# A hybrid encoder layer on eight cores: mixers and feed-forward parts apart, with transposing DMAs

## The edit

The blocks first all go through the mixer. It stores the residual rows (float32) and the rows normalized for the feed-forward part (bf16) in device memory. Attention of block b+1 now runs between the mixer's units of block b (gates, branches, output projection, convolution input). Then ten feed-forward stages follow, of 1024 tokens each, with their own layout of SBUF and eight PSUM banks; each loads the normalized rows with two transposing DMAs, and the down projection is one chain of 22 matmuls per bank. Mixer inputs from block 4 on are turned by a transposing DMA from SBUF to SBUF, a tile of 128 tokens at a time; blocks 0 to 3 are still turned by TensorE. The casts of the feed-forward weights are spread over the mixers. The convolution's result shares a buffer with its input, the exponentials have three buffers and are multiplied in place, and the mixer input has three buffers instead of two.

```diff
-NG0, NG1 = 6, 5
-NF = 2 * (NG0 + NG1)
-KC0 = {0: (0, 6, 12), 1: (12, 17, 22)}
+NG = 11
+NF = 2 * NG
+KD = (0, 8, 15, 22)
 KVW = [("win", 1), ("win", 2), ("win", 3), ("win", 5)]
 EARLY = [(0, 2), (0, 3)] + [(b, i) for b in (1, 2, 3) for i in range(4)]
 NE = 10
...
     def w_ffn(self):
-        out = []
-        for ph in range(2):
-            out += [("wfi", ph * NG0 + gi) for gi in range((NG0, NG1)[ph])]
-            out += [("wfd", ph, n, s) for n in range(2) for s in range(2)]
-        return out
+        return [("wfi", g) for g in range(NG)] + [("wfd", n, s) for n in range(2) for s in range(3)]
+
+    def w_front(self, b):
+        out = [("win", 0)] if b < self.NB else []
+        return out + ([("win", 1), ("win", 2)] if b < self.NB else [])
 
     def w_mixer(self, b):
         out = [("win", 4), ("wbr", 0), ("win", 6), ("win", 7), ("wbr", 1), ("win", 8), ("win", 9)]
-        if 1 < b < self.NB:
-            out += [("win", 0)]
-        out += [("wout", 0), ("wout", 1)]
-        if 1 < b < self.NB:
-            out += KVW
-        return out
+        z, wout = [("win", 3), ("win", 5)], [("wout", 0), ("wout", 1)]
+        if b == self.NB:
+            return out + wout
+        return out + (z + wout if b == self.NB - 1 else wout + z)
 
     def weights_in_order(self):
-        wseq = [("win", 1), ("win", 2), ("win", 0), ("win", 3), ("win", 5)] + [("win", 0)] + KVW + self.w_mixer(1)
-        for b in range(2, self.NB + 1):
-            wseq = wseq + self.w_mixer(b) + self.w_ffn()
-        return wseq + self.w_ffn()
+        wseq = [("win", 1), ("win", 2), ("win", 0), ("win", 3), ("win", 5)]
+        for b in range(1, self.NB + 1):
+            wseq = wseq + self.w_front(b) + self.w_mixer(b)
+        for s in range(self.NB // 2):
+            wseq = wseq + self.w_ffn()
+        return wseq
 
     def cast_upto(self, n):
...
-        self.cast_upto(NSLOT + 1 + (self.turns // 6 if self.turns < 48 else 2 + self.turns // 8))
+        n = self.turns
+        self.cast_upto(NSLOT + 1 + n // 6 if n < 48 else 14 + max(0, (n - 100) // 30))
...
+            if n == 1:
+                self.norm_tile("f", b, i, 2)
+                self.later(1, lambda: self.put("x1out", b, i))
+                self.later(3, lambda: self.put("fxout", b, i))
+                if b < self.NB:
+                    self.later(10, lambda: self.put("xw", b + 1, i))
...
+    def ffn_units(self, s):
         ws, units = {}, []
 
-        def in_unit(ph, gi, jj, u):
-            if jj == 0 and u == 0:
-                ws["fi"] = self.wnext(("wfi", ph * NG0 + gi))
-            jl = gi * 2 + jj
+        def in_unit(g, jj, h, u):
+            if jj == 0 and h == 0 and u == 0:
+                ws["fi"] = self.wnext(("wfi", g))
+            j = g * 2 + jj
             if u == 0:
                 ws["s"] = self.silus
                 self.silus += 1
-            t = self.unit(ws["fi"], ("fi", b, ph, jl, u), ws["s"], self.count.get("mx", 0), self.last_cg, self.last_y)
+            t = self.unit(ws["fi"], ("fi", s, j, h, u), ws["s"], self.count.get("mx", 0), self.last_cg)
             if u == 1:
-                self.at["silu", ws["s"]] = self.last_up = t
-
-        def dn_unit(ph, n, s, i):
-            if i == 0:
-                ws["fd"] = self.wnext(("wfd", ph, n, s))
-                if s == 0:
-                    ws["bk"] = [self.turn() for _ in range(4)]
-            t = ws["bk"][i]
-            if s == 0:
-                if i == 3:
-                    self.group_done[ws["fd"]] = ("half", self.bump("half"))
-            else:
-                self.group_done[ws["fd"]] = ("bank", t)
-                self.at["dn", b, ph, n, i] = t
-            self.put("dn", b, ph, n, s, i, t, ws["fd"])
-            if s == 1 and ph == 1 and n == 1:
-                self.square("y", b, i)
+                self.at["silu", ws["s"]] = t
+
+        def dn_unit(n, r):
+            if r == 0:
+                for k in range(3):
+                    ws[k] = self.wnext(("wfd", n, k), keep=k)
+            t = self.turn()
+            self.at["dn", s, n, r] = t
+            last = r == 7
+            if last:
+                for k in range(2):
+                    self.group_done[ws[k]] = ("half", self.bump("half"))
+                self.group_done[ws[2]] = ("bank", t)
+            self.put("dn", s, n, r, t, ws[0], last)
+            if n == 1:
+                self.square("y", s, r)
 
                 def out():
-                    self.scale("y", b, i)
-                    self.put("store", b, i)
-                    if 1 < b < self.NB:
-                        self.load_xw(b + 1, i)
+                    self.scale("y", s, r)
+                    self.put("store", s, r)
                 self.later(2, out)
 
-        for ph in range(2):
-            for gi in range((NG0, NG1)[ph]):
-                for jj in range(2):
+        for g in range(NG):
+            for jj in range(2):
+                for h in range(2):
                     for u in range(2):
-                        units.append((8, lambda ph=ph, gi=gi, jj=jj, u=u: in_unit(ph, gi, jj, u)))
-            for n in range(2):
-                for s in range(2):
-                    for i in range(4):
-                        units.append((KC0[ph][s + 1] - KC0[ph][s], lambda ph=ph, n=n, s=s, i=i: dn_unit(ph, n, s, i)))
+                        units.append(lambda g=g, jj=jj, h=h, u=u: in_unit(g, jj, h, u))
+        for n in range(2):
+            for r in range(8):
+                units.append(lambda n=n, r=r: dn_unit(n, r))
         return units
...
+    def turned(self, b):
+        return [(0.64 + 0.1 * i, lambda i=i: self.put("xt", b, i)) for i in self.pre_tiles(b)]
...
-        self.weave(self.q_units(2), self.trs(3))
-        self.weave(self.kv_units((3,)), self.attn_chunks(2, (0, 1), behind=2), behind=2)
-        self.weave(self.z_units((3,)), self.attn_chunks(2, (2, 3), behind=2), behind=2)
-        self.weave(self.bg_units(1) + self.merge_units(1), [],
-                   extras=[(0.3, lambda: self.put("consts", ("gffn", "gfin")))] + self.slow_load(0.02, 4, 0) + self.slow_norm(0.5, 4, 0) + self.slow_load(0.72, 4, 1))
-        self.put("move")
-        self.guest = False
-        self.weave(self.wout_units(1), [],
-                   extras=self.conv_extras(2) + self.slow_norm(0.3, 4, 1) + [(0.3 + 0.23 * i, lambda i=i: self.put("spill", i)) for i in range(4)])
-        for b in range(2, NB + 1):
-            nt = b + 2
+        for b in range(1, NB + 1):
             if b < NB:
-                self.weave(self.bg_units(b) + self.merge_units(b), [], extras=() if b > 2 else (
-                    [(0.45 + 0.1 * i, lambda i=i: self.load_xw(2, i)) for i in range(4)] + self.slow_load(0.02, 4, 2) + self.slow_norm(0.5, 4, 2) + self.slow_load(0.72, 4, 3)))
-                self.weave(self.q_units(b + 1) + self.wout_units(b), self.trs(nt), lead=0.2 if b == 2 else 0.0,
-                           extras=self.slow_norm(0.0, 4, 3) if b == 2 else ())
-                self.weave(self.kv_units((nt,)) + self.z_units((nt,)), [self.norm2_tr(b, i) for i in range(4)],
-                           lead=0.35 if b == 2 else 0.25)
-                self.weave(self.ffn_units(b), self.attn_chunks(b + 1), extras=self.conv_extras(b + 1) + self.pre_extras(nt + 1))
-                self.casting = False
+                self.weave(self.q_units(b + 1) + self.kv_units((b + 2,)), self.trs(b + 2), until=0.33 if b < NB - 1 else 0.5,
+                           extras=self.conv_extras(b) if b > 1 else ())
+                units, extras = self.bg_units(b) + self.merge_units(b), self.pre_extras(b + 3) + self.turned(b + 3)
+                if b == 1:
+                    extras = extras + [(0.2, lambda: self.put("consts", ("gffn",)))]
+                if b < NB - 1:
+                    units = units + self.wout_units(b) + self.z_units((b + 2,))
+                else:
+                    units = units + self.z_units((b + 2,)) + self.wout_units(b)
+                    extras = extras + self.conv_late(b + 1)
+                self.weave(units, self.attn_chunks(b + 1), extras=extras)
             else:
-                self.put("unspill")
-                self.weave(self.bg_units(b) + self.merge_units(b), [],
-                           extras=[(0.64 + 0.1 * i, lambda i=i: self.norm_tile("f", 1, i)) for i in range(4)])
-                self.weave(self.wout_units(b), [self.norm2_tr(1, i) for i in range(4)], until=0.5)
-                self.weave(self.ffn_units(1), [self.norm2_tr(b, i) for i in range(4)], lead=0.08, until=0.3)
-                self.weave(self.ffn_units(b), [])
+                self.weave(self.bg_units(b), [])
+                self.put("fxload", 0)
+                self.weave(self.merge_units(b), [])
+                self.put("gfin")
+                self.weave(self.wout_units(b), [])
+            self.casting = False
+        for s in range(NB // 2):
+            units = self.ffn_units(s)
+            for k, f in enumerate(units):
```

(187 more changed lines are left out.)

276 lines of the change are left out of this document (107 added, 169 removed).

## What the kernel has to compute

```python
def mixer(xn, w_in, b_gate, rpb, conv_w, w_attn_branch, w_conv_branch, w_out):
    proj = jnp.einsum('bld,de->ble', xn, w_in)
...
    q, k, v, u, bg, cg, gl = jnp.split(proj, splits, axis=-1)
    a = neighbourhood_attention(q, k, v, rpb)                           # (B, L, D_ATTN)
    c = bg * short_conv(cg * u, conv_w)                                 # (B, L, D_CONV)
    gates = jax.nn.sigmoid(gl + b_gate)                                 # (B, L, 2*D_MODEL)
    g_a, g_c = jnp.split(gates, 2, axis=-1)
    merged = g_a * jnp.einsum('ble,ed->bld', a, w_attn_branch) + g_c * jnp.einsum('ble,ed->bld', c, w_conv_branch)
    return jnp.einsum('bld,de->ble', merged, w_out)
...
        x = x + mixer(rms_norm(x, norm_mix_g[i]), ...)
        x = x + swiglu(rms_norm(x, norm_ffn_g[i]), w_ffn_in[i], w_ffn_down[i])
    return rms_norm(x, norm_final_g)
```

## Where the time went without the edit

| | before |
|---|---|
| median of 3 runs | 4747.74 us (4742.8 to 4747.92) |
| profiled execution, its own time | 4750.27 us |
| its span in the profile, slowest core | 4748.7 us |
| TensorE matmul busy | 4592.6 us, 97% |
| VectorE busy | 2259.5 us, 48% |
| ScalarE busy | 1373.7 us, 29% |
| GpSimd busy | 542.0 us, 11% |
| bytes moved by DMA | 813.25 MB, mean 171 GB/s |
| chain of work that ended last | TensorE 92%, DMA 3%, issue 2%, VectorE 1%, ScalarE 1% |

### One profiled run, no edit

One profiled execution on the slowest core, in us unless ns is written; L12 is line 12 of the kernel. 1 busy time (PEld: TensorE's weight loads), 2 busy tenths in 40 slices (PEclk: granted clock), 3 DMA queues, 4 the chain that ended last, 5 costly groups with the idle time before them and its releaser, 6 DMA issues.

```text
span 4748.7 us, 73649 instructions; the slowest of 8 cores (4732.6 to 4748.7 us)
## 1 busy us (share of the span) xinstructions
PE 4592.6 (97%) x25786; PEld 2273.3 (48%) x26296; DVE 2259.5 (48%) x3602; ACT 1373.7 (29%) x2123; POOL 542.0 (11%) x888
## 2 busy tenths in 40 slices
PE   6879899999999999999999999999999999999998
PEld 3434344545454545454545454444444444545443
DVE  5434444445454545454545454545454544445443
ACT  5322232322322233232323232222223232222211
POOL 2000101010101010101010101011110101010200
PEclk9999999999999999999999999999999999999999
DMA  9999745454545454545454545445454545454543
GB/s 217 175 226 196 199 149 178 162 169 167 185 151 176 161 184 144 191 141 191 142 198 145 191 144 187 162 174 176 155 173 158 191 149 175 160 173 163 189 160 125
DMA packets 165461, 813.25 MB, mean 171 GB/s; under 512 B 15984, under 2 KB 47344, under 8 KB 100976
## 3 DMA queue, kind: packets, MB, share of 16 engines
q1 hardware_dynamic: 101952, 662.21, 41.6%
q0 software_dynamic: 63152, 146.29, 12.6%
HBM read 790.09 MB, written 76.02 MB: 182 GB/s over the span
## 4 chain that ended last, share of the span: by engine, by line
PE 92%; DMA 3%; issue 2%; DVE 1%; another core or an unknown queue 1%; ACT 1%; POOL 0%; SPq 0%; DVEq 0%; POOLq 0%; ACTq 0%
PE ps L892 70%; PE ps L993 15%; PE ps L1010 3%; PE ps L1025 2%; PE ps L928 2%; DMA sb_ring<-s_win 1%; DMA sb_xin<-x 1%; DMA sb_cT<-x 1%; DMA sb_ring<-s_wout 1%; DMA y<-sb_xw 0%; ACT sb_pexp L1118 0%; DVE sb_er L1160 0%; ACT sb_tmp L1058 0%; POOL sb_st L858 0%
## 5 line engine op out<-in xcount | busy, mean ns | idle before, releaser
L892 PE MATMUL ps<-sb_mx,sb_ring 128*128 128x512 bf16 x6489 | 1473.9, 379 | 10.5
L892 PE MATMUL ps<-sb_xnT,sb_ring 128*128 128x512 bf16 (+1 forms) x5963 | 1348.1, 378 | 35.1 <-DMA sb_ring<-s_win 20.1
L892 PEld LDWEIGHTS ps<-sb_mx,sb_ring 128*128 128x128 bf16 x6688 | 651.9, 98 | 724.4 <-issue 3.8
L892 PEld LDWEIGHTS ps<-sb_xnT,sb_ring 128*128 128x128 bf16 x6112 | 590.1, 98 | 726.7 <-issue 49.2
L993 PE MATMUL ps<-sb_ring,sb_hT 128*128 128x512 bf16 x3426 | 775.7, 379 | 4.9
L1111 ACT ACTIVATE sb_tmp<-ps 128x512 f32<-128x512 f32 x440 | 262.6, 597 | 948.8 <-PE ps L892 948.6
L993 PEld LDWEIGHTS ps<-sb_ring,sb_hT 128*128 128x128 bf16 x3520 | 340.4, 98 | 380.7
L1254 DVE SCALAR_TENSOR_TENSOR sb_tmp<-sb_tmp,ps 128x512 f32<-128x512 f32 x440 | 302.6, 688 | 458.2 <-ACT sb_tmp L1111 457.5
L1229 DVE SCALAR_TENSOR_TENSOR sb_tmp<-sb_tmp,ps 128x512 f32<-128x512 f32 x320 | 219.8, 688 | 586.4 <-PE ps L892 577.0
L1101 ACT ACTIVATE sb_tmp<-ps,sb_bg 128x512 f32<-128x512 f32 x320 | 219.1, 687 | 679.6 <-PE ps L892 613.9
L854 POOL TENSOR_SCALAR sb_st<-sb_st 128x1 f32<-128x1 f32 x244 | 53.6, 220 | 3117.2 <-ACT sb_xntm L1058 2327.3
(11 more groups left out here) (113 smaller groups left out, 3086.4 us busy)
## 6 DMA issues: line engine op xcount, KB each, us to landing
sb_ring<-s_wfi SPq DMA_DIRECT2D x220, 1024.0 KB, 5.7
sb_ring<-s_win SPq DMA_DIRECT2D x195, 1024.0 KB, 6.8
sb_ring<-s_wfd SPq DMA_DIRECT2D x80, 768.0 KB, 5.0
sb_ring<-s_wfd SPq DMA_DIRECT2D x80, 640.0 KB, 4.5
sb_ring<-s_wbr SPq DMA_DIRECT2D x40, 1024.0 KB, 7.9
sb_ring<-s_wout SPq DMA_DIRECT2D x40, 1024.0 KB, 8.8
y<-sb_xw POOLq DMA_DIRECT2D x76, 512.0 KB, 8.2
sb_xw<-x POOLq DMA_DIRECT2D x72, 512.0 KB, 6.6
```

The source lines that it names most:

```text
L892: ins = handle.matmul(out_ap, l, m, start=(start and k == 0), stop=(stop and k == n - 1), skip_group_check=not (start and stop))
```

## On the chip

Run time went up by 4.2%.

| | before | after |
|---|---|---|
| ratio to before, 95% interval | 1 | 1.0425, 1.041 to 1.0439 |
| time that this ratio gives | 4747 us | about 4949 us |
| profiled execution, its own time | 4750.27 us | 4952.06 us |
| its span in the profile | 4748.7 us | 4950.5 us |
| TensorE matmul busy | 4592.6 us, 97% | 4636.8 us, 94% |

The kernel became 4.2% slower, about 202 us. The ratios compare executions in which both dies took about the same time; the median over all executions of the changed kernel, 5065 us, has others in it.

What follows compares the result with a forecast made beforehand. The prediction took TensorE to bound the kernel nearly everywhere. From 4748 us it took 95 for chunks and 30 for early idle time and added 35 for waits and the stages' meeting: 4658 us, range 4605 to 4735 us.

Steps and rivals of the forecast that it cites:

- New waits in the mixer: In the mixer blocks, with attention woven into the mixer alone: 1.5 us a block of new waits allowed, 30 us.
- near half loaded: In the mixer blocks: ScalarE and VectorE, shared by exponentials, gates and branches, both stay near half loaded.
- Attention packed closer: In a mixer block: exponentials come about 5 us apart, where between feed-forward units it was 7.
- twenty exponentials at 1022 ns: In a mixer block's attention: some twenty exponentials of 1022 ns each, sharing ScalarE and VectorE with gates and branches.
- Transposing DMAs as the strongest way to a slower kernel: On the SyncE queue: weights queue behind slow transposing DMAs, keys wait; 9 us a block, 180 us, 4833 us; slower overall 0.09.
- 95 us from 1200 removed chunks: On TensorE: 1200 of 1312 turned 128x128 chunks for the two norms go, 79 ns each, saving 95 us.
- 124 us of work: A mixer block on TensorE: 448 wide matmuls of 227 ns, 102 us, and some 22 us of attention.
- 30 us from fewer casts at the start: Between 150 and 600 us: spreading feed-forward weight casts over the mixers saves half of 63 us idle, about 30 us.
- Weights shared by two blocks bring nothing directly: In the feed-forward part: weights are loaded once for two blocks, but their transfers were hidden, so nothing is gained directly.
- 5 us where the stages meet: Where the stages meet: 5 us of added time allowed.

## Looking back

### Why the prediction was wrong

The prediction was 4658 us with 88% for faster; the kernel took about 4949 us. **The main cause of the outcome is the order of the work inside the mixer blocks, which makes TensorE wait and run part of the time at half clock: a mixer block took 127.9 us where the kernel before needed 114.9 us, 208 us over 16 blocks.** With the convolution's input projections moved ahead of the output projection and the weighted values issued one score tile (a group of four score matmuls) later, and nothing else changed, the kernel took 0.9953 of the time before (interval 0.9911 to 0.9995), 224 us less than the changed kernel.

- *New waits in the mixer: 1.5 us a block, 30 us in all.* This is the step that failed. TensorE was idle for 12.3 us a block, and the half clock took some 4 us more. The three main waits in the changed kernel are 126 us before the weighted values, 64 us before the output projection and 41 us before the keys, 231 us in all, and the stretches at half of the full clock grew from 71 to 219 us, which costs half of the growth, 74 us by an estimate. The prediction argued from the shares of the engines ("near half loaded"). They stayed so: VectorE was busy for 980 of 2047 us in the mixers, ScalarE for 791. A half-loaded engine still delays TensorE when the next unit of the list needs its result at once.
- *What it overlooked.* Before the change, the next block's query projections stood between the last merge and the output projection, and hid GpSimd's sum. The diff puts the output projection directly behind the merge. It could be read from the diff, with a sum of 1.27 us on the page and the multiplication of 0.69 us before it. Moving the convolution's input projections there alone gave 140 us. By the traces 61 us are this wait, 41 us the wait for the keys, which went too without being aimed at, and half of 105 us the clock.
- *Attention packed closer.* The prediction saw score tiles come 5 us apart instead of 7 and took it to be harmless. At that pace a product was often not ready when its values were due. Issuing the values one tile later alone gave only 32 us (50 to 70 us on the two cores where the clock did not interfere), because waits moved to the scores and the keys; on top of the moved convolution input it gave 84 us (1.013 to 0.9953). The costs do not simply add: one wait can cover for another. The "twenty exponentials at 1022 ns" a block are a misreading, as 230 in 20 blocks are 11 or 12 of that length and the 290 others take 683 ns each; the busy time of ScalarE comes out about the same.
- *Transposing DMAs as the strongest way to a slower kernel, at 4833 us.* They were named for the right outcome but were not its main cause. With the mixer inputs turned by TensorE again and nothing else changed, the kernel took 4943 to 4947 us, hardly less than 4949 us. The DMAs are slow all the same: 13.0 us from issue to landing for 256 KB, and they hold SyncE's queue, on which the weights also are. In one block the four held it for 28 us. The Trainium skill, "DMA: Bandwidth & Descriptors", section "Latency and other measured facts", gives 261 GB/s for a transposing DMA in one case, from which an estimate would be 1.0 us for 256 KB; the landing of 13.0 us in this trace, beside weights and rows, decides here.
- *95 us from 1200 removed chunks, 79 ns each.* Right in kind, too large, and hidden by the waits. The 79 ns are busy time by count, and the last matmul of a run overlaps what follows. Eight chunks hold TensorE for 0.44 us in the kernel before, 56 ns each, so 1200 are 67 us. In the same way a wide matmul takes 216 ns and not 227 ns, since its group of 7040 has only 6489 in the trace, and a mixer block is not 124 us of work but about 111 us. Once the order no longer made TensorE wait, exchanging 560 chunks (31 us) for transposing DMAs was worth 50 to 78 us, since waits for the copies of the turned tiles go too.
- *30 us from fewer casts at the start.* Nothing came of it in these traces. TensorE's idle time between 150 and 600 us went from 63 to 54 us, but the granted clock between 150 and 300 us fell from 0.99 to 0.93 (0.93 and 0.94 in the 300 us behind). The output projection of the third block began at 503.8 us; in the kernel before it began at 613.5 us with one feed-forward block of 113.9 us done by then, which leaves 499.6 us.
- *Weights shared by two blocks bring nothing directly, 5 us where the stages meet.* The first held: the feed-forward half ran without a gap at 215.8 ns a matmul, with the DMA share down to 0.36. The junction was worse than thought: in the last mixer block, which has no attention to fill its gaps, TensorE was idle for 21 of 99 us, 11.4 us of it for one weight load.
- *What is left of the forecast.* Even with the order mended the kernel stands at about 4725 us and not at 4658 us: later mixer blocks take 112 to 113 us, but the four from 490 us on, while weights are being cast, 118 to 127 us.

### What to carry to other kernels

Before work is moved in a list that all engines follow, look at each pair of neighbours on the bottleneck engine: if the second needs what the first sends through one or two other engines, something independent has to stand between them, however lightly those engines are loaded. Filler is a resource; a stage that gives its filler (here the feed-forward units) away must get another. When several such waits exist, cure them together and judge the sum, since what one cure gives can go into the next wait: the later values were worth 32 us alone and 84 us on top of the other cure.

### What the runs showed of the hardware

Short waits cost more than their own length here. In the changed kernel's block from 1418 to 1544 us no single wait was longer than 4.2 us, and the clock still stood at half for 10 us of it (mean 0.96). With the convolution's input ahead of the output projection and the values one tile later, only 6.8 of the 1300 us from 1000 us on were at half clock.

Two executions also had a granted clock of 0.81 on some of their cores, for 151 and 159 us on the two read here, where TensorE was busy nearly all the time. In 95 us at that clock TensorE did 364 matmuls, on cores of the same execution at full clock 441 or 442. What brings it on was not found.

Matmuls overlap, so a group's busy time by its count can overstate what one costs: for runs of eight chunks 79 ns against 56 ns from start to start.

A transposing DMA from SBUF to SBUF of 256 KB held SyncE's queue for 4.8 us (median; 11.2 us at most) and landed after 13.0 us, while one from device memory, of 1 MB, held it for 4.3 us and landed after 6.8 us in the quiet feed-forward half. Whether the size, the source or the traffic beside it makes the difference was not taken apart.
